# Decoder trunk step in split fp32: first tokens and weight tiles in feature halves, and other orders at the layer-norm edges

**Profiler page.** One profiled execution on the slowest core, in us unless ns is written; L12 is line 12 of the kernel. 1 busy time (PEld: TensorE's weight loads), 2 busy tenths in 40 slices (PEclk: granted clock), 3 DMA queues, 4 the chain that ended last, 5 costly groups with the idle time before them and its releaser, 6 DMA issues.

```text
span 1007.3 us, 18179 instructions
## 1 busy us (share of the span) xinstructions
PE 981.1 (97%) x7530; PEld 961.1 (95%) x7530; DVE 663.2 (66%) x956; ACT 468.0 (46%) x778; POOL 114.7 (11%) x118
## 2 busy tenths in 40 slices
PE   7999999999999999999999998999999999999995
PEld 7999999999999999999898998999999999999995
DVE  5797642567776468726667678998644477774457
ACT  4465521255555235555555456665421355553231
POOL 2100000101100000106242012000000000000003
PEclk9999999999999999999999999999999999999998
DMA  9545356444435244362022457064443344435402
GB/s 264 127 120 163 106 115 155 96 121 120 106 95 185 89 125 85 99 190 78 16 84 61 138 144 205 8 179 104 136 127 84 95 108 113 125 108 186 148 22 89
DMA packets 142482, 118.81 MB, mean 118 GB/s; under 512 B 13754, under 2 KB 140446, under 8 KB 142384
## 3 DMA queue, kind: packets, MB, share of 16 engines
q1 hardware_dynamic: 130280, 105.46, 34.3%
q0 software_dynamic: 10880, 10.49, 7.3%
q10 hardware_dynamic: 1240, 1.70, 1.3%
HBM read 113.69 MB, written 4.95 MB: 118 GB/s over the span
## 4 chain that ended last, share of the span: by engine, by line
PE 89%; DVE 5%; ACT 3%; issue 1%; DMA 1%; SPq 0%; DVEq 0%; POOL 0%; ACTq 0%
PE banks L1065 42%; PE banks L1079 25%; PE banks L888 17%; PE banks L1251 2%; DVE w_lo L1833 1%; ACT w_hi L1375 1%; ACT x_hi L1557 1%; DMA w_raw<-in_ffn_w_gate 1%; PE banks L1297 1%; PE banks L1295 1%; DVE rstd L2089 1%; DVE x_res L2096 1%; DVE x_res L2076 0%; DVE w_lo L1861 0%; PE banks L942 0%
## 5 line engine op out<-in xcount | busy, mean ns | idle before, releaser
L1079 PE MATMUL banks<-h_hi,w_hi 128*128 128x280 f32 (+3 forms) x480 | 139.3, 290 | 0.0
L1079 PE MATMUL banks<-h_hi,w_lo 128*128 128x280 f32 (+3 forms) x480 | 139.0, 290 | 0.0
L1079 PE MATMUL banks<-h_lo,w_hi 128*128 128x280 f32 (+3 forms) x480 | 138.8, 289 | 0.0
L888 PE MATMUL banks<-x_hi,w_hi 128*128 128x280 f32 (+1 forms) x416 | 126.2, 303 | 3.6 <-DVE w_lo L1833 1.6
L888 PE MATMUL banks<-x_lo,w_hi 128*128 128x280 f32 (+1 forms) x416 | 120.9, 291 | 0.0
L888 PE MATMUL banks<-x_hi,w_lo 128*128 128x280 f32 (+1 forms) x416 | 120.9, 291 | 0.0
L1065 PE MATMUL banks<-x_hi,w_hi 128*128 128x280 f32 (+1 forms) x400 | 115.8, 290 | 0.4 <-DVE x_res L2046 0.4
L1833 DVE TENSOR_TENSOR w_lo<-w_raw,w_hi 128x1024 fp32r<-128x1024 f32 (+1 forms) x66 | 78.1, 1186 | 57.6 <-ACT w_hi L1375 57.1
L1065 PE MATMUL banks<-x_hi,w_lo 128*128 128x280 f32 (+1 forms) x400 | 115.8, 290 | 0.0
L1065 PE MATMUL banks<-x_lo,w_hi 128*128 128x280 f32 (+1 forms) x400 | 115.6, 289 | 0.0
L1065 PE MATMUL banks<-t_hi,w_hi 128*128 128x280 f32 x336 | 98.4, 293 | 1.9 <-ACT ln_sum L1477 1.9
(11 more groups left out here) (238 smaller groups left out, 2659.4 us busy)
## 6 DMA issues: line engine op xcount, KB each, us to landing
w_raw<-in_ffn_w_down SPq DMA_DIRECT2D x30, 512.0 KB, 4.2
more_raw<-in_ffn_w_down SPq DMA_DIRECT2D x28, 512.0 KB, 3.6
w_raw<-in_ffn_w_gate SPq DMA_DIRECT2D x24, 512.0 KB, 4.1
w_raw<-in_ffn_w_up SPq DMA_DIRECT2D x24, 512.0 KB, 5.0
more_raw<-in_ffn_w_gate SPq DMA_DIRECT2D x20, 512.0 KB, 4.1
more_raw<-in_ffn_w_up SPq DMA_DIRECT2D x20, 512.0 KB, 5.0
w_raw<-in_w_in SPq DMA_DIRECT2D x14, 512.0 KB, 4.5
more_raw<-in_ffn_w_up POOLq DMA_DIRECT2D x20, 256.0 KB, 4.4
```

The source lines that it names most:

```text
L888: mm = nc.tensor.matmul(out[:, 0:n], w[:, t, :], x(k), start=(k == ends[0] and w is hi and x is rhs_hi), stop=(k == ends[1] and w is lo))
L1079: mm = nc.tensor.matmul(out, w[:, k - k0, c * P:(c + 1) * P], h[:, k, at], start=(k == 0 and w is hi and h is h_hi), stop=(ku == KU - 1 an ...
```

**Starting point.**

- Median of 3 runs: 1010.77 us (1009.84 to 1012.57)
- Profiled execution, its own time: 1009.12 us
- Its span: 1007.3 us
- TensorE (PE) busy: 981.1 us, 97%
- VectorE (DVE) busy: 663.2 us, 66%
- ScalarE (ACT) busy: 468.0 us, 46%
- GpSimd (POOL) busy: 114.7 us, 11%
- Mean granted TensorE clock: 0.995
- Chain of waits, share by engine: PE 89%, DVE 5%, ACT 3%, issue 1%, DMA 1%

**Task.**

```python
def swiglu(x, wg, wu, wd):
    return (jax.nn.silu(x @ wg) * (x @ wu)) @ wd

def trunk_layer(x, attend, conv_prev, w_in_l, conv_w_l, w_out_l, wg_l, wu_l, wd_l, g_l, b_l):
    x = layer_norm(DN_ALPHA * x + 0.5 * swiglu(x, wg_l[0], wu_l[0], wd_l[0]), g_l[0], b_l[0])
    y, ks, vs, cs = token_mixer(x, attend, conv_prev, w_in_l, conv_w_l, w_out_l)
    x = layer_norm(DN_ALPHA * x + y, g_l[1], b_l[1])
    x = layer_norm(DN_ALPHA * x + 0.5 * swiglu(x, wg_l[1], wu_l[1], wd_l[1]), g_l[2], b_l[2])
    return x, ks, vs, cs
```

**Change tried.** The first loads are issued as left feature halves (tiles 0 to 3) of the three token tiles, left halves of weight units 0 and 1, then the right halves. TensorE transposes the left halves, then alternates half units with the transposes of the right halves. ScalarE and VectorE split tokens and weights in the same halves. Units 2 and 3 are multiplied in halves too, between the transposes of part 1. At the edges: the squares of a layer norm are made in the order 0, 1, 4, 5, 6, 7, 2, 3; in the second feed-forward, centring and squares of layer norm 3 stand ahead of the splits of the next weight units; the mean products and waits move; residual biases of layer norm 0 move into the input projection; some adds and SiLUs of pairs 0 and 1 move; block "21" of the first pair is loaded first; GpSimd's first row sum of the second feed-forward comes behind the sum of squares.

```diff
+        LN_ORDER = (0, 1, 4, 5, 6, 7, 2, 3)
+        def ln_place(L, c):
+            return KT * L + LN_ORDER.index(c) + 1
...
             def pair(f, j):
-                for b in ("11", "12", "21", "22"):
+                for b in ("21", "11", "12", "22") if f + j == 0 else ("11", "12", "21", "22"):
...
+            def load_first():
+                for right in range(2):
+                    feats = slice(D_MODEL // 2 * right, D_MODEL // 2 * (right + 1))
+                    for t in X_PARTS[0]:
+                        first, end = max(t * XT - N_META, 0), (t + 1) * XT - N_META
+                        at = N_META if t == 0 else 0
+                        landed = (x_in, x_in_right)[right][t]
+                        sp.dma_start(x_rows[at:at + end - first, t, feats], x_prompt[0, first:end, feats]).then_inc(landed, 16)
+                        if t == 0:
+                            sp.dma_start(x_rows[0:N_META, 0, feats], meta_tokens[:, feats]).then_inc(landed, 16)
+                    for u in range(2):
+                        w = (w_gate, w_up)[u][0, 0].rearrange("(k p) n -> p k n", p=P)
+                        sp.dma_start(raw((u, ""), KT)[:, QT * right:QT * (right + 1), :], w[:, QT * right:QT * (right + 1), 0:P]
+                                     ).then_inc(weights_in[RAW[u, ""]] if right else top_in[u], 16)
...
+            def half_unit(u, right):
+                if u < 2 and not right:
+                    pe.wait_ge(top_lo, u + 1)
+                else:
+                    unit_split(u)
+                for k in range(QT * right, QT * (right + 1)):
+                    pe.wait_ge(x_ready, k + 1)
+                    mm = products(acc[u], u, range(k, k + 1), *x_operands(0, 0), t0=k)
+                if right:
+                    mm.then_inc(steps_done, 1)
...
             def gate_up_first(f):
                 if f == 0:
-                    unit_pair(0, acc[0:2], 0, 0, run=4)
-                    tokens(1, range(0, 4))
-                    unit_pair(2, acc[2:4], 0, 0, run=4, chunks=range(0, 4))
-                    tokens(1, range(4, KT))
-                    unit_pair(2, acc[2:4], 0, 0, run=4, chunks=range(4, KT))
+                    half_unit(0, 0)
+                    tokens(0, range(QT, KT))
+                    half_unit(1, 0)
+                    half_unit(0, 1)
+                    half_unit(1, 1)
+                    half_unit(2, 0)
+                    half_unit(3, 0)
+                    half_unit(2, 1)
+                    tokens(1, range(0, QT))
+                    half_unit(3, 1)
+                    tokens(1, range(QT, KT))
...
-                            if (v, k) == (0, 3):
+                            if (v, k) == (0, 2):
                                 ln_mean_part(3, KT - 1)
...
             def tokens(part, chunks):
-                    pe.wait_ge(x_in[t], 16 * X_DMAS[t])
+                    if part == 0 and chunks[0]:
+                        pe.wait_ge(x_in_right[t], 16 * X_DMAS[t])
+                    else:
+                        pe.wait_ge(x_in[t], 16 * X_DMAS[t])
-                        if part == 0 and t == X_PARTS[0][-1] and c == KT - 1:
+                        if part == 0 and t == X_PARTS[0][-1] and c == QT - 1:
                             keep_busy(8)
...
-            tokens(0, range(KT))
+            tokens(0, range(QT))
             feed_forward(0)
...  wi_step (TensorE)
+                    if m == 0:
+                        pe.wait_ge(x_ready, 2 * KT + k + 1)
                     mm = products(acc[z_bank(m)], n, range(k, k + 1), *x, t0=k)
-                    if (m, k) == (0, 1):
+                    if (m, k) == (0, 2):
                         ln_mean(1)
...
-            pe.wait_ge(x_ready, 3 * KT)
...  ScalarE
-                if s == 1:
+                if s == 1 and j > 1 or s == 2 and j == 1:
                     silu_first(f, j)
...
-            def ln_square(L, chunks=range(KT)):
-                for c in chunks:
-                    act.wait_ge(centered, KT * L + c + 1)
+            def ln_square(L):
+                for c in LN_ORDER:
+                    act.wait_ge(centered, ln_place(L, c))
...
-                    if f == 0 and e in (7, 8):
-                        bias_residual(0, range(4 * (e - 7), 4 * (e - 6)))
...
                 if f == 1:
+                    ln_square(3)
                     act.wait_ge(outputs_out, 16 * MIXER_OUTS)
                     next_hi(U_GU[1] + 4)
                     next_hi(U_GU[1] + 5)
-                    ln_square(3)
...
+            def half_hi(u, right):
+                act.wait_ge(weights_in[RAW[u, ""]] if right else top_in[u], 16)
+                at = slice(QT * right, QT * (right + 1))
+                nc.scalar.activation(split_hi(u, KT)[:, at, :], raw((u, ""), KT)[:, at, :], ACT.Copy
+                                     ).then_inc(hi_ready if right else top_hi, 1)
             for c in range(1, KT, 2):
                 token_copy(0, c)
                 token_hi(0, c - 1)
-                if c == 1:
-                    weight_hi(0)
+                if c % 4 == 1:
+                    half_hi(0, c // 4)
                 token_hi(0, c)
-                if c == 3:
-                    weight_hi(1)
+                if c % 4 == 3:
+                    half_hi(1, c // 4)
...
-                if 4 <= m < 4 + KT:
-                    bias_residual(1, [m - 4])
+                if AB <= m < AB + 2 * KT:
+                    bias_residual((m - AB) // KT, [(m - AB) % KT])
...  VectorE
                     block_sum(f, j, 0)
+                    if j == 2:
+                        add_c22(f, 1)
                     block_sum(f, j, 3)
...
-                elif s == 4:
+                elif s == 4 and j > 1:
                     add_c22(f, j)
...
-            def ln_center(L, chunks=range(KT)):
+            def ln_center(L):
                 dve.wait_ge(mean_done, L + 1)
-                for c in chunks:
+                for c in LN_ORDER:
...
-                    if f == 0 and e == 5:
-                        ln_apply(0, LN_PIECES[e][2:])
+                    if f == 0 and e in (6, 8):
+                        ln_apply(0, [3 + e // 2])
...
                 if f == 1:
+                    ln_center(3)
+                    ln_sum_squares(3)
                     dve.wait_ge(outputs_out, 16 * MIXER_OUTS)
                     next_lo(U_GU[1] + 4)
-                    ln_center(3)
-                    ln_sum_squares(3)
                     next_lo(U_GU[1] + 5)
...
-            for c in (0, 2, 4):
-                token_copy(0, c)
-            token_lo(0, 0)
-            weight_lo(0)
-            token_lo(0, 1)
-            token_copy(0, 6)
-            token_lo(0, 2)
-            token_lo(0, 3)
-            weight_lo(1)
-            for c in range(4, KT):
-                token_lo(0, c)
+            def half_lo(u, right):
+                dve.wait_ge(hi_ready if right else top_hi, u + 1)
+                at = slice(QT, KT - POOL_TILES) if right else slice(0, QT)
+                nc.vector.tensor_tensor(split_lo(u, KT)[:, at, :], raw((u, ""), KT)[:, at, :],
+                                        split_hi(u, KT)[:, at, :].bitcast(F32), ALU.subtract
+                                        ).then_inc(lo_ready if right else top_lo, 1)
+            for right in range(2):
+                c0 = QT * right
+                token_copy(0, c0)
+                token_copy(0, c0 + 2)
+                token_lo(0, c0)
+                half_lo(0, right)
+                for c in range(c0 + 1, c0 + QT):
+                    token_lo(0, c)
+                half_lo(1, right)
...  GpSimd
-            second_row_sum(1, 0)
             ln_sum_squares(3)
-            for j in range(1, N_PAIRS):
+            for j in range(N_PAIRS):
                 second_row_sum(1, j)
```

More of the change, by code:

```diff
@@ L436, in build @@
         x_in = [sem(f"x_in{i}") for i in range(N_XT)]
+        x_in_right = [sem(f"x_in_right{i}") for i in X_PARTS[0]]
+        top_in = [sem(f"top_in{i}") for i in range(2)]
+        top_hi = sem("top_hi")
+        top_lo = sem("top_lo")
         consts_in = sem("consts_in")
@@ L765, in feed_forward @@
                 if f == 0:
-                    load_tokens(0)
-                for u in range(4):
+                    load_first()
+                for u in range(2 if f == 0 else 0, 4):
                     gate_up(f, u)
@@ L2081, in ln_sum_squares @@
                 for c in range(5, KT):
-                    dve.wait_ge(squared, KT * L + c + 1)
+                    dve.wait_ge(squared, ln_place(L, c))
                     if c >= 6:
@@ L2483, in ln_sum_squares @@
                 for c in range(1, 4):
-                    pool.wait_ge(squared, KT * L + c + 1)
+                    pool.wait_ge(squared, ln_place(L, c))
                     if c >= 2:
```

**Effect.** The kernel now needs 1.1% less time.

The changed kernel takes 999.41 us (median of 4, 999.14 to 1000.98) against 1010.75 us before (4 runs beside it, 1009.84 to 1012.57): ratio 0.9889, 95% interval 0.9872 to 0.9906, or 11.3 us less.

A forecast was written before the change was run, and what follows sets the result against it. The prediction took TensorE, busy for 97% of the span, to bound the kernel. Start 2.7, layer-norm edges 2.0 and pair waits 1.0 us sum to 5.7 us less, so 1005.0 us, range 1001.5 to 1009.0.

The forecast's parts named there:

- start: First loads to the end of units 0 and 1: feature halves finish these about 4 us sooner, counted as 2.7 us.
- layer-norm edges: TensorE's 4.0 us wait at the layer norms' variance sums: reordered squares, centring, mean and waits give back about half, 2.0 us.
- waits inside the pair steps: TensorE's waits of 2.1 and 1.9 us in the pair steps: the moved sum and SiLU give back about 1.0 us.
- The bound: Whole kernel: TensorE is busy for 97% of the span, so time falls only where it idles or is clocked down.
- new gaps: At the start: short gaps between the halves may cost clock again, so 2.7 us is counted instead of 4.
- the right halves land no earlier: At the start: right halves land no earlier than whole tiles before; their copies, splits and GpSimd's low split part follow.
- full clock: First 48 products: 8.5 us at granted clock 0.80 for 6.2 us of work; units 0 and 1 end near 17.5 us.
- VectorE's own work: At the start: VectorE, busy 7.86 of 8.70 us while the halves are prepared, may eat a part of the gain.
- The way to the other side: Interleave gaps keep the clock low for 10 us, costing about 5 us; edge waits only move: 1013 us; slower 0.06.

**Why the prediction was right in its direction and too small by half.**

Forecast: 1010.77 less 5.7 us (start 2.7, layer-norm edges 2.0, waits inside the pair steps 1.0), 1005.0 us. Measured: 999.41 us, 11.3 us less. The main cause is the order of work on ScalarE, VectorE and GpSimd around the layer norms and in pair 1: with these moves and the old start the kernel took 1001.82 us against 1011.02, 9.2 us less.

**The bound was right.** "TensorE sets the time, so only its idle time and low clock can be won": it was busy for 981.1 us before and 981.4 us after.

**The start was right in size, and in part by luck.** Forecast 2.7 us: units 0 and 1 done 4 us sooner, at 17.5 us, less 1.3 us for new gaps. The kernel without the new start takes 2.4 us more than the whole change (1001.82 against 999.41). The first product came at 13.13 us before and at 9.03 to 9.50 us in three of the four traces with halves (10.40 in the fourth); the 48 products of units 0 and 1 ended at 21.83 us before and at 18.99 to 19.49 us in those three (20.91 in the fourth), 2.3 to 2.8 us sooner and not 4. The 1.3 us was taken off for clock lost in new gaps; no clock was lost, and what kept the gain below 4 us are the waits: that the sum still came out near the time is luck. That the right halves land no earlier was right: the last tokens of the first part land at 11.38 us instead of 8.65. In the trace of the changed kernel TensorE waits 1.0 us for GpSimd's low part, 0.7 us for a token split of VectorE inside the left half and 0.4 us for a weight split.

What the forecast had wrong here is the clock. It read the 8.5 us of these 48 products, 6.2 us of work, beside a granted clock of 0.80, and took a part of the gain from full clock. Two other kernels with the old start ran them at a granted clock of 1.00, and they took 8.66 us in both, against 8.70 us before. Of one of them this is the stretch (length, then busy time of PE, PEld, DVE, ACT, POOL, granted clock, DMA share, GB/s), with VectorE at work for 7.87 us of it:

```profile
13.13:21.83 8.70, 7.52 (x51) 6.62 (x52) 7.87 (x11) 4.65 (x9) 3.56 (x3) 1.00 1.10 285
```
```profile
15.51 0.40 PE L894 MATMUL banks<-x_hi,w_hi 128*128 128x280 f32 x1 [0.59 <-DVE x_lo L2261]
...
19.58 0.40 PE L894 MATMUL banks<-x_hi,w_hi 128*128 128x280 f32 x1 [0.36 <-DVE x_lo L2261]
```

At full clock TensorE only waited longer for VectorE's token splits. In a third kernel with the old start the low stretch, as long but 1.1 us later, cost about 0.6 us (9.27 us). No trace with halves shows a low clock under the products, but by these rows that is worth 0.0 to 0.6 us, and two of the four traces without halves show none either.

With the new start alone the kernel gained only 1.8 us (1009.21 against 1011.02, ratio 0.9984, interval 0.9976 to 0.9993): 1.2 us of it was lost again just ahead of the pair steps, waiting for a row sum of weights whose DMA landed at 40.38 us. In the traces of the whole change, which loads that sum's first block first, the wait is absent. The forecast hadn't seen this step. Here it was not VectorE's own work that ate the gain, as the forecast had feared: VectorE waited for a DMA.

**The pair waits were mis-sized, and this is one half of the miss.** The forecast took 1.0 us for a sum and a SiLU moved inside the pair steps. In the trace of before TensorE waited 2.1 and 1.9 us there, all at pair 1 and twice each; I took 1.0 us of these 4.0 without asking what stood ahead of the late instruction. With only the two moves in pair 1 undone, the kernel took 1004.06 us, 4.65 us more than 999.41, and both waits were back (2.2 and 1.9 us). The trace of before had the answer: ScalarE idle for 3.47 us ahead of a SiLU, and the copy that TensorE waited for right behind it:

```profile
76.64 0.67 ACT L1503 ACTIVATE h_f<-h_f 128x560 f32<-128x560 f32 x1 [3.47 <-DVE h_f L1960]
77.22 0.62 ACT L1477 ACTIVATE ln_sum<-banks 128x560 f32<-128x560 f32 x1
```

The Trainium skill, "PSUM — Partial Sum Buffer", section "Engine vs sequencer instructions", says that the queues of ScalarE, VectorE and GpSimd are strictly first in, first out; the trace agrees, as that copy ran at 77.22 us, right behind the SiLU at 76.64.

**The layer-norm edges were mis-sized, and this is the other half.** I counted half of the 4.0 us waited at the variance sums, 2.0 us. These were 0.92 us at layer norm 1, which stayed (0.91 us after), and 3.05 us at layer norm 3, which went whole. The moves at layer norm 3, with the new order of centring and squares in every layer norm, took the kernel from 1010.88 to 1005.63 us, 5.25 us. Its trace leads that of before by 3.6 us at the end: 0.4 us ahead of layer norm 3, where the new order had shortened a wait for layer norm 0 from 0.82 to 0.21 us, and 3.2 us from there on. The other 1.8 us is the gap between the profiled execution of before (1009.12 us) and its median, and two things can make the wait dearer than this one profile shows. First, GpSimd: it issued the second DMA of its row sum only when the first had landed, and where that landed at 618.53 us instead of 617.08 the wait was 4.95 us. Moving this row sum alone brought 1.3 us (1009.62 against 1010.88, ratio 0.999, interval 0.9981 to 0.9999). Second, the clock: the wait may bring TensorE down to 1.2 GHz behind it. With 3.04 us of waiting the granted clock was 0.66 from 623 to 628 us in one trace (1.6 us lost, 0.6 us of it made up soon after) and 1.00 in the trace of before; with 4.95 us it was 0.50; with no wait it was 1.00 from 618 to 624 us. How often the executions of before lose clock at this place is open, as a mean over a whole execution doesn't say where clock was lost. These means are on record, though: 16 of 32 executions of before have 0.990 to 0.993, below the 0.995 of the profiled one, and all 5 with the moves at layer norm 3 have 0.995 to 0.997. In one set of 17 executions of before, the 11 with the lower clock have a median of 1011.34 us and the other 6 one of 1009.26; in the other set of 15 the difference is smaller (5 at 1011.50, 10 at 1010.43). With the order on the three engines put back as before in the whole change, the wait came back at 2.37 us and the kernel took 1002.47 us, 3.1 us more than 999.41: the new order of the squares, which stayed, and the earlier mean keep a part of the gain. The split between these two was not run.

**The profile of before flattered it.** Its own time is 1009.12 us, its kernel's median 1010.8 to 1011.0 us. I took each wait at the length of this one execution. The three parts (2.4 and 4.65 us taken out of the whole change, 5.25 us put into before) sum to 12.3 us against 11.3 us, so they overlap or err by about 1 us; what the wait for layer norm 0 gave (about 0.6 us, inside the 5.25) was not measured apart.

**The way to the other side did not come.** It had the clock low for the first 10 us under the products and waits moved from engine to engine. The halves do leave gaps, 2.1 us in three waits, but no low stretch under products, and the waits of 3.05 us at layer norm 3 and of 4.0 us in pair 1 went without coming up elsewhere (0.5 us is left inside the pair steps).

**What to carry to other kernels.**

Where TensorE waits for a small copy or sum, look at what stands ahead of it on its engine: an instruction that itself waits, or work needed only later, is moved behind it, and the whole wait can be won (two moved instructions: 4.0 us of waiting, 4.65 us of time here). Count such a wait in full once its blocker is seen, and as more than its length where it may drop the clock or hangs on a DMA whose landing varies. When a start is made faster, ask which DMA further back is next to be late. And before a low clock is given a price, look at what TensorE would wait for at full clock: here 48 products took 8.70 us at 0.80 and 8.66 us at 1.00, as VectorE's splits set the pace in both.

**What the runs showed of the hardware beyond what was expected.**

- GpSimd's own DMAs (256 KB each, added onto SBUF) came one after another: where no other work stood between, each was issued 0.3 us after the landing of the one before (33.00 and 33.26, 38.21 and 38.47, 617.08 and 617.41 us before), and GpSimd did nothing in between, 4.9 us at layer norm 3. What holds it was not tried.
- TensorE's clock fell to its low level behind a wait of 3.04 us in one trace and not behind one of 3.05 us in another, at the same place of the program.
- VectorE's sum of two SBUF tiles of 280 columns took 1.07 us beside GpSimd's sum in the trace of before, and 0.44 us at the same place after. The Trainium skill, "Advanced Engine Details and Errata", section "GPSIMD Details", says that GpSimd shares a read and a write interface with VectorE and conflicts with VectorE instructions with two SBUF inputs. The rows agree as far as they go: in the trace of before VectorE's sum began at 621.19 us, while GpSimd's sums ran from 620.26 to 621.96; after, VectorE's began at 614.40 us and GpSimd's next one only at 614.67.
